# Key products taken by tile of x, row broadcasts by DMA, and the residual added by VectorE, in a hybrid attention layer

### What does this kernel compute?

```python
h = rmsnorm(x, norm1_g)
qa, ka, va, qb, kb, vb, qc, kc, vc, qd, kd, vd, fd = jnp.split(h @ w_in, offsets, axis=-1)
...                                     # four causal head groups A, B, C, D
mix = jnp.concatenate([from_heads(o_a), from_heads(o_b), from_heads(o_c), from_heads(o_d)], axis=-1)
x = x + group_rmsnorm(mix, mix_norm_g) @ w_out
h = rmsnorm(x, norm2_g)
x = x + (jax.nn.silu(h @ w_gate) * (h @ w_up)) @ w_down
return rmsnorm(x, final_g)
```

### Which lines change?

- The loads and splits of the two opening key pieces are interleaved with the tiles of x, and TensorE takes both pieces on each tile of x before it goes to the next. One warm-up product fewer.
- The mask row and the final gain come by DMA, each with its row repeated over the partitions, instead of by one-row products: the mask row after piece 6, the gain on ScalarE's queue behind the third chunk of gate and up.
- The vectors come on ScalarE's queue. The store of the bias rows goes from SyncE's queue to GpSimd's, so SyncE's later loads no longer stand behind it.
- The gates are turned by transposes instead of products with the identity.
- y isn't put into the down banks any more; VectorE adds it to the finished sum of each half, and ScalarE squares that sum.

```diff
-WARM_UP = 4
+WARM_UP = 3
...
+FIRST_LOADS = ((0, 0, (0, 1)), (1, 0, (2, 3)), (0, 1, ()), (1, 1, (4, 5, 6, 7)))
...
-    for p, half, tiles in ((0, 0, (0, 1, 2, 3)), (0, 1, (4, 5, 6, 7)), (1, 0, ()), (1, 1, ())):
+    for p, half, tiles in FIRST_LOADS:
         step("split_first", p, half)
         for k in tiles:
             step("split_x", k)
     for p in range(2):
         free(slot_of[p][0], ("raw", p))
-    step("keep_gain")
...
     step("turn_y", 0)
-    step("add_y", 0)
...
                 step("turn_y", 1)
-                step("add_y", 1)
                 step("square_y")
...
         step("drain_gu", c)
+        if c == 2:
+            step("load_gain")
...
-        gain_row, future_row, ones_row = flat(keys, 1, D_MODEL), keys[0:1, 2, :], q_rows[0:1, :]
+
+        gain_rows = keys[:, 0, :]
...
         y = keys[:, 3, :]
+        z_sum = y
...
-            load_first(0, 0)
-            sp.dma_start(vec[:], vectors).then_inc(vec_landed, 16)
-            for k in range(NK // 2):
-                load_x(k)
-            load_first(0, 1)
-            for k in range(NK // 2, NK):
-                load_x(k)
-            load_first(1, 0)
-            load_first(1, 1)
+            for p, half, tiles in FIRST_LOADS:
+                load_first(p, half)
+                for k in tiles:
+                    load_x(k)
             load(2)
...
-            for p in range(4, 8):
+            for p in range(4, 7):
                 load(p)
-            sp.wait_ge(rows_ready, 2)
-            sp.dma_start(bias_rows.ap(), rows).then_inc(rows_stored, 16)
+            sp.dma_start(valid, bass.AP(tensor=future.tensor, offset=0, ap=[[0, P], [1, SEQ]])).then_inc(future_landed, 16)
+            load(7)
             for p in (8, 9, 10):
                 load(p)
...
             pool.memset(minus_half[:], -0.5).then_inc(zeros_ready, 1)
-            pool.memset(ones_row, 1.0).then_inc(zeros_ready, 1)
...
+                elif e[0] == "table":
+                    pool.wait_ge(rows_ready, 2)
+                    pool.dma_start(bias_rows.ap(), rows).then_inc(rows_stored, 16)
...
-            act.dma_start(future_row, bass.AP(tensor=future.tensor, offset=0, ap=[[SEQ, 1], [1, SEQ]])).then_inc(row_landed, 16)
-            act.dma_start(gain_row, bass.AP(tensor=final_gain.tensor, offset=0, ap=[[D_MODEL, 1], [1, D_MODEL]])).then_inc(row_landed, 16)
+            act.dma_start(vec[:], vectors).then_inc(vec_landed, 16)
...
+                elif e[0] == "load_gain":
+                    act.wait_ge(scores_ready, PAIRS)
+                    for side in range(2):
+                        act.dma_start(gain_rows[side_rows(side), :],
+                                      bass.AP(tensor=final_gain.tensor, offset=side * SEQ, ap=[[0, OWN], [1, SEQ]]))\
+                            .then_inc(gain_landed, 16)
...
-                    act.wait_ge(*z_done(half))
-                    act.activation(unread_z[half], y_bank(half), ACT.Square,
+                    act.wait_ge(z_added, half + 1)
+                    act.activation(unread_z[half], z_sum[:, half_cols(half)], ACT.Square,
                                    accum_out=z_squares[:, half:half + 1]).then_inc(z_squared, 1)
...
-            dve.wait_ge(rows_spread, 1)
-            dve.tensor_copy(valid, spread_bank(0)).then_inc(future_kept, 1)
-
...
-                elif e[0] == "keep_gain":
-                    dve.wait_ge(rows_spread, 2)
-                    dve.tensor_copy(gain_rows[:], spread_bank(1)).then_inc(gain_kept, 1)
...
-                elif e[0] == "square_z" and e[1] == 0:
-                    cols = half_cols(0)
-                    dve.wait_ge(z_squared, 1)
-                    dve.tensor_tensor(z_gained[:, cols], y_bank(0), gain_rows[:, cols], ALU.mult).then_inc(z_gain_ready, 1)
+                elif e[0] == "square_z":
+                    half = e[1]
+                    cols = half_cols(half)
+                    dve.wait_ge(*z_done(half))
+                    dve.tensor_tensor(z_sum[:, cols], y_bank(half), y[:, cols], ALU.add).then_inc(z_added, 1)
+                    if half == 0:
+                        dve.wait_ge(z_added, 1)
+                        dve.wait_ge(gain_landed, 32)
+                        dve.tensor_tensor(z_gained[:, cols], z_sum[:, cols], gain_rows[:, cols], ALU.mult).then_inc(z_gain_ready, 1)
...
-                    dve.scalar_tensor_tensor(z[:, cols], y_bank(1), z_rstd[:], gain_rows[:, cols], ALU.mult,
+                    dve.scalar_tensor_tensor(z[:, cols], z_sum[:, cols], z_rstd[:], gain_rows[:, cols], ALU.mult,
                                              ALU.mult).then_inc(z_scaled[1], 1)
...
-            pe.wait_ge(zeros_ready, 3)
-            pe.wait_ge(row_landed, 32)
-            pe.matmul(spread_bank(0), ones_row, future_row, start=True, stop=True).then_inc(rows_spread, 1)
-            for side in range(2):
-                mm = pe.matmul(spread_bank(1)[side_rows(side), :], ones_row[:, 0:OWN], gain_row[:, side * SEQ:(side + 1) * SEQ],
-                               start=True, stop=True)
-            mm.then_inc(rows_spread, 1)
...
-            def first_keys(a):
-
-                p, bank = PIECE_AT["k", GROUP_D, a], bank_of(("project_k", GROUP_D, a))
-                for k in range(NK):
+            def first_keys():
+
+                units = [(0, 0), (0, 1), (1, 0), (1, 1)] + [(a, k) for k in range(2, NK) for a in range(2)]
+                for a, k in units:
+                    p, bank = PIECE_AT["k", GROUP_D, a], bank_of(("project_k", GROUP_D, a))
                     (hi, lo), (x_high, x_low) = weight(p, k * P, P), rows_of(k, 0, NT)
...
-                        mm = pe.matmul(ps[0:HEADS_D, TURN, t * P:(t + 1) * P], vals[:, 0, t, GROUP_COLS:V_COLS], ident,
-                                       start=True, stop=True)
+                        mm = pe.transpose(ps[0:HEADS_D, TURN, t * P:(t + 1) * P], vals[:, 0, t, GROUP_COLS:V_COLS], ident)
...
-                elif e[0] == "add_y":
-                    half = e[1]
-                    pe.wait_ge(y_kept, half + 1)
-                    pe.matmul(y_bank(half), ident, y[:, half_cols(half)], start=True, stop=False)
...
+                    if f == 0:
+                        pe.wait_ge(y_kept, half + 1)
                     wait_landed(pe, p)
                     pe.wait_ge(hidden_ready, f * P // GU + 1)
                     w = raw_piece(p)
-                    mm = own_rows(y_bank(half), hidden[:, f, :], w[:, cols], w[:, SEQ + cols.start:SEQ + cols.stop], False,
+                    mm = own_rows(y_bank(half), hidden[:, f, :], w[:, cols], w[:, SEQ + cols.start:SEQ + cols.stop], f == 0,
                                   f == FC - 1)
```

More of the change, by code:

```diff
@@ L523, in hybrid_layer @@
         rstd_row = sb("rstd_row", [P, SEQ])
-        gain_rows = sb("gain_rows", [P, SEQ])
         const = sb("const", [P, CONST_COLS])
@@ L593, in hybrid_layer @@
         sums_turned = sem("sums_turned")
[L594 to L597, removed]
+        future_landed = sem("future_landed")
+        gain_landed = sem("gain_landed")
         pick_landed = sem("pick_landed")
@@ L651, in hybrid_layer @@
         down_done = sem("down_done")
+        z_added = sem("z_added")
         z_squared = sem("z_squared")
@@ L762, in y_done @@
             return (out_done, 1) if half == 0 else (pieces_used, USED_AT[PIECE_AT["out", PAIRS - 1, 0]])
-        def spread_bank(row):
-            return ps[:, TURN + 1 if row == 0 else PROJ_BANKS[2], :]
         def z_done(half):
@@ L896, in _ @@
                 elif e[0] == "mask_bias":
-                    pool.wait_ge(future_kept, 1)
+                    pool.wait_ge(future_landed, 16)
                     mask = bias_of(1)
@@ L1121, in _ @@
                     dve.scalar_tensor_tensor(log_f, z_gate, 0.0, soft, ALU.min, ALU.subtract).then_inc(gate_step, 1)
-                    dve.wait_ge(zeros_ready, 5)
+                    dve.wait_ge(zeros_ready, 4)
                     dve.wait_ge(gate_step, 3)
@@ L1259, in first_keys @@
                     mm = pe.matmul(bank, hi, x_low, start=False, stop=k == NK - 1)
-                mm.then_inc(pieces_used, 1)
+                    if k == NK - 1:
+                        mm.then_inc(pieces_used, 1)
             for e in EVENTS:
@@ L1284, in _ @@
                 elif e[:2] == ("project_k", GROUP_D):
-                    first_keys(e[2])
+                    if e[2] == 0:
+                        first_keys()
                 elif e[0] in ("project_k", "project_vc"):
@@ L1299, in _ @@
                     wait_bank(pe, e)
-                    if (g, t) == (GROUP_D, 0):
-                        pe.wait_ge(gain_kept, 1)
                     for k in range(NK):
@@ L1342, in _ @@
                     pe.wait_ge(table_landed, 48)
-                    pe.wait_ge(future_kept, 1)
                     for part, (at, width) in enumerate(((0, SEQ), (SEQ, ROW - SEQ))):
```

### What did one profiled run look like?

The page is one execution under the profiler, slowest core; times in us unless marked ns, Lnnn a source line. Parts: engine busy times, 40 slices in busy tenths (PEclk is TensorE's granted clock), DMA queues, the critical chain, the costliest instruction groups (busy, mean ns, idle before and its releaser), DMA issues.

```text
span 194.4 us, 3399 instructions; the slowest of 8 cores (193.4 to 194.4 us)
## 1 busy us (share of the span) xinstructions
PE 186.5 (96%) x1358; PEld 126.5 (65%) x1358; DVE 56.0 (29%) x109; ACT 61.2 (31%) x130; POOL 41.3 (21%) x62
## 2 busy tenths in 40 slices
PE   7998999999999999999999999999999999999990
PEld 3276669989886999788879786533333333666660
DVE  0299340246995300601232411101021020200001
ACT  3486821358224615210256574240000000000011
POOL 3002000999999840100000111001000000000001
PEclk9969999999999999999999999999999999999999
DMA  4999969999999995395999999999999999999702
GB/s 93 288 312 297 328 179 274 303 249 298 316 343 344 346 338 174 111 292 169 269 310 308 294 375 325 312 332 362 328 311 336 336 314 318 343 355 334 228 3 54
DMA packets 17636, 54.42 MB, mean 280 GB/s; under 512 B 2710, under 2 KB 3130, under 8 KB 17620
## 3 DMA queue, kind: packets, MB, share of 16 engines
q1 hardware_dynamic: 16480, 52.96, 85.4%
q0 software_dynamic: 816, 0.84, 1.9%
q10 hardware_dynamic: 324, 0.40, 0.8%
HBM read 53.90 MB, written 0.29 MB: 279 GB/s over the span
## 4 chain that ended last, share of the span: by engine, by line
PE 57%; issue 30%; DMA 4%; SPq 3%; DVE 1%; POOL 1%; ACT 1%; POOLq 0%; ACTq 0%
PE ps L1231 12%; PE ps L1233 11%; PE ps L1232 11%; PE ps L1238 9%; DMA raw<-in_weights 4%; SPq L833 2%; PE ps L1361 2%; PE ps L1389 2%; PE ps L1376 2%; PE ps L1256 1%; PE ps L1257 1%; PE ps L1259 1%; PE ps L1269 1%; DVE w_lo L1075 1%; PE ps L1404 1%
## 5 line engine op out<-in xcount | busy, mean ns | idle before, releaser
L1239 PE MATMUL ps<-raw,h 128*64 128x128 f32 (+2 forms) x120 | 30.6, 400 | 0.0
L1238 PE MATMUL ps<-raw,h 128*64 128x128 f32 (+2 forms) x120 | 30.5, 400 | 0.0
L1231 PE MATMUL ps<-w_hi,h 128*128 128x256 f32 (+1 forms) x96 | 28.2, 294 | 0.0
L1232 PE MATMUL ps<-w_lo,h 128*128 128x256 f32 (+1 forms) x96 | 27.0, 281 | 0.0
L1233 PE MATMUL ps<-w_hi,h 128*128 128x256 f32 (+1 forms) x96 | 27.0, 281 | 0.0
L1238 PEld LDWEIGHTS ps<-raw,h 128*64 128x64 f32 x120 | 14.1, 137 | 12.6 <-issue 11.4
L801 DVE TENSOR_TENSOR w_lo<-raw,w_hi 128x1024 fp32r<-128x1024 f32 (+1 forms) x12 | 16.0, 1347 | 19.7 <-ACT w_hi L938 19.7
L1231 PEld LDWEIGHTS ps<-w_hi,h 128*128 128x128 f32 x96 | 18.1, 189 | 2.4 <-issue 2.2
L1232 PEld LDWEIGHTS ps<-w_lo,h 128*128 128x128 f32 x96 | 18.2, 189 | 0.0
L1233 PEld LDWEIGHTS ps<-w_hi,h 128*128 128x128 f32 x96 | 18.1, 189 | 0.0
L1231 PE MATMUL ps<-h,w_hi 128*128 128x512 f32 (+1 forms) x48 | 17.6, 366 | 0.0
(11 more groups left out here) (178 smaller groups left out, 357.9 us busy)
## 6 DMA issues: line engine op xcount, KB each, us to landing
raw<-in_weights SPq DMA_DIRECT2D x53, 512.0 KB, 16.9
tile_slots<-in_weights SPq DMA_DIRECT2D x16, 512.0 KB, 13.0
split_slots<-in_weights SPq DMA_DIRECT2D x15, 512.0 KB, 13.3
raw<-in_weights SPq DMA_DIRECT2D x11, 256.0 KB, 14.8
raw<-in_x_turned SPq DMA_DIRECT2D x8, 256.0 KB, 6.8
raw<-in_weights SPq DMA_DIRECT2D x2, 520.0 KB, 9.6
bias<-in_weights SPq DMA_DIRECT2D x2, 512.0 KB, 12.8
vals<-in_weights SPq DMA_DIRECT2D x2, 512.0 KB, 15.5
```

The costliest lines, as they stand in the source:

```text
L1231: pe.matmul(bank, a[0], b[0], start=first, stop=False)
L1232: pe.matmul(bank, a[0], b[1], start=False, stop=False)
L1238: pe.matmul(bank[side_rows(0), :], rows, low, start=start, stop=stop)
L1239: return pe.matmul(bank[side_rows(1), :], rows, high, start=start, stop=stop)
```

### How long did it take before?

| | before |
|---|---|
| median time of 3 runs | 196.08 us |
| the profiled execution's own time | 196.18 us |
| its span, slowest core | 194.4 us |
| TensorE busy | 186.5 us (96%) |
| ScalarE, VectorE, GpSimd busy | 61.2, 56.0, 41.3 us |
| moved by DMA | 54.42 MB, mean 280 GB/s |
| warm-up products | 1.31 to about 7.3 us |
| one-row products (lines 1220, 1222) | 7.26 to about 9.4 us |
| key products of group D (lines 1256 to 1259) | 9.76 to about 23.4 us |
| table of biases; first value tile starts | 23.38; 24.45 us |
| gates turned (line 1338) | 8 records, 42.0 to 43.0 us |
| last down product; last instruction | about 188.7; 194.4 us |

### What was expected?

The prediction took TensorE, busy 96% of the span, as the bound. 196.1 - 2.6 (opening) - 0.6 (identity products) - 0.4 (gates) + 0.5 (add at the end) = 193.0 us, range 191.5 to 195.3.

### Faster or slower?

About level: a run takes 0.25% more time than it did.

The changed kernel takes 196.56 us (median of 8 runs) where the kernel before takes 195.92 to 196.27 us: ratio 1.0025, 95% interval [1.0014, 1.0035]. It is slower by about 0.5 us. (On both sides some executions of 215 to 225 us, with one die at a lower clock, are left out of the ratio.)

A forecast was written before the change was run, and what follows sets the result against it.

The forecast's parts named there:

- TensorE bounds the kernel where the change acts: Whole kernel: TensorE, busy 96% of the span, sets the time, so only its earlier start, fewer products or end wait count.
- The first key product can start near 7.3 us: Opening: without the one-row products and the mask row's copy, the first key product starts near 7.3 us, not 9.76 us.
- The opening gains 2.6 us: Opening: a gain capped at about 3.0 us, counted as 2.6 us because half clock might return or lengthen.
- a cost of 0.4 us: Opening: gaps may bring back or lengthen TensorE's half clock (9.7 to 12.5 us before), so 2.6 us counted, not 3.0.
- The cap that the forecast named: Opening: the second value piece's low part ends at 22.98 us whatever TensorE does, capping the gain at about 3.0 us.
- The strongest way to the other side: Opening: shorter warm-up and idle stretches keep TensorE at half clock until about 19 us; gain used up, about 196.5 us.
- the forecast's own later terms: Behind the opening: identity products save 0.6 us, gates as transposes 0.4 us; the add at the end costs 0.5 us.
- The second identity product: Later part: the second identity product that added y goes, saving about 0.5 us.
- The first, which filled a wait: Later part: the first identity product that added y goes; it filled a wait, so perhaps 0.1 us is freed.
- The gates as transposes: Later part: turning the gates as transposes saves about 0.4 us of 0.95 us.
- The add by VectorE at the end: End: a VectorE add of 0.42 us plus hand-over between last product and square costs about 0.5 us.

### Why was the prediction wrong?

**The main cause.** The kernel is as fast as its slowest core, and the new opening has two kinds of cores. On four of eight the key products start at 6.1 to 7.5 us, and those cores end at 190.1 to 191.0 us, where all eight ended at 193.4 to 194.4 us before. On the other four, one of each pair of neighbours, the first weights are ready only at 6.3 to 7.1 us. TensorE has run out of warm-up products by then, stands idle, and is then granted half clock, 1.2 GHz, for 6.8 us; those cores end at 194.0 to 194.7 us. Both halves of this were undone, on another chip, where the changed kernel stood at 0.9993 of the kernel before and that one takes 204.6 us. With six warm-up products instead of three no core fell to half clock in the opening and the time was 0.6% lower. With the 13.5 KB load of the vectors (the norms' gains and other small constants) back between the first weights and the first tile of x, no core was late and the time was 0.7% lower. With both it was 1.1% lower, which is 2.3 us.

**TensorE bounds the kernel where the change acts:** right on the first chip. There each core's end moved with its opening, from 3.3 us earlier to 1.4 us later, and the later parts changed the span by no more than 0.8 us beside it. On the second chip it holds less well: in the kernel before with only the vectors' load moved, the late cores finished their keys about 1 us later than the first chip's cores do, and the time stayed the same (1.0006).

**The first key product can start near 7.3 us, since the one-row products and VectorE's copy no longer stand before it:** right for four cores (6.1 to 7.5 us), wrong for the four that set the time (8.6 to 9.8 us). I took the 4.5 us at which the split of the first weights began in the old trace as given. The change issues the first x tile at 1.18 instead of 1.65 us, and it removes work that had hidden a late landing from the start of the keys. The move of the vectors' load was not among the terms at all. The Trainium skill, in "HBM Reference", Specifications (TRN2), says that the two cores of a pair share the bandwidth of one memory domain. The trace agrees only so far as one core of each pair is the late one, with 108 GB/s from 2 to 4 us where its neighbour has 186. A full memory is not what the trace shows: the two got 294 GB/s together then, and 784 GB/s from 12 to 14 us. Why it is one whole core of the pair, and why the small load in between evens it out, no run shows.

**The opening gains 2.6 us: this is the step that failed.** The term measured as a loss of 1.05 us on the slowest core (the product that needs the second value piece starts at 27.04 instead of 25.99 us), while on the four early cores that product ran at 22.3 to 23.0 us, where before it ran at 25.1 to 26.0 us over the eight cores. For half clock the forecast allowed a cost of 0.4 us. Half clock lasted 3.4 us before and 6.8 us after. An estimate of what that costs: key products start every 0.43 us at half clock and every 0.23 us at full clock, so 6.8 us put TensorE back by 3.2 us, and 3.4 us by 1.6 us.

The idle stretch of 1.93 us before the keys was new. In "TensorE: Matmul & The Clock Gate", What's actually happening, the Trainium skill has it that the low clock is the resting state and activity releases the full one; the trace agrees, as six warm-ups kept all eight cores at full clock and three left every late core at half. It is no simple rule of one idle stretch, though. With four warm-ups, one late core kept full clock behind 2.02 us of idle and another lost it behind 1.70 us, and with the vectors' load moved back, three cores that were not late lost it behind 0.65 to 0.98 us.

The cap that the forecast named, the low part of the second value piece (22.98 us before, 23.43 us on core 7 after), did not bind there: TensorE came 3.6 us behind it. Nor was it fixed: on core 2 it ended at 21.34 us.

**The strongest way to the other side** was half clock until about 19 us, through the shorter warm-up and idle stretches, so that the opening gains nothing, for 196.5 us. The mechanism is half of what happened: half clock there was, though it ended at 17.7 us, and the late landing was not in it. That the number is off by only 0.1 us is luck. With the forecast's own later terms (1.0 us saved, 0.5 us lost) an opening that gains nothing gives 195.6 us; in fact the opening lost 1.05 us and the later parts saved 0.75 us. It was left outside the range (191.5 to 195.3 us) although the old trace showed half clock on five of eight cores already, behind an idle stretch of 0.38 us on the slowest, and I had read it on one.

**Behind the opening the terms held, one of them by more than forecast.** The second identity product: 0.5 forecast, 0.43 us measured. The first, which filled a wait: 0.1 forecast, nothing. The gates as transposes: 0.4 forecast, 0.62 us measured, since the next product now starts 0.35 instead of 0.97 us after the first of them, on all eight cores. The add by VectorE at the end: +0.5 forecast, +0.49 us. Another 0.17 us on the slowest core comes from eight transposes that the change doesn't touch: they take 1.00 us where they wait for ScalarE's probabilities and 0.83 us where they don't, and in the kernel before both kinds of core are found. Without that, and with an unchanged opening, the kernel would be some 0.6 us faster, by this sum; that was not run.

### What carries over to other kernels?

Where all cores start at once and the slowest counts, read the opening on every core, not on the one that was slowest before; a product or a copy that looks like pure cost may be hiding a spread in landing times. When warm-up work is cut, compare its end with the latest first operand over all cores. Three spare products put back the last key product of the early cores by about 0.7 us, which cost nothing, as those cores don't set the time; an idle stretch of 1.93 us was followed by 6.8 us at half clock on a core that does. And moving even a 13.5 KB load to another queue changes when its neighbours are issued; look at who lands late.

### What was unexpected of the hardware?

- With the first tile of x issued right behind the first weights, one core of each pair of neighbours, and never both, had its first weights late, in all seven traces of kernels with that order (28 of 28 pairs; the split began at 5.98 to 7.84 us on the late core). With the vectors' load between them none had, in the three traces of kernels with that order: the split of the first weights began at 3.4 to 5.2 us on all 24 cores. Which of the pair is late changes from run to run. Whether it is x's earlier issue or the load on ScalarE's queue that does it was not tested apart.
- On the second chip the granted clock went to 0.81 at 15 to 17 us on every core with six warm-ups and the vectors' load on SyncE's queue. In the kernel before with that load on ScalarE's queue it did so at 22 to 23 us on six cores and not before 30 us on two. So an earlier start may be paid back in part by an earlier fall there, and the 2.3 us may understate what the two causes cost on the first chip. The Trainium skill, "TensorE: Matmul & The Clock Gate", Seeing it yourself, tells of a peak-current limit that takes a die to 13/16 of its clock once three of its cores run dense matmuls. The 0.81 of the second chip agrees with that figure. The first chip doesn't agree with the condition: with all eight cores at work its granted clock was 1.00 from 20 to 186 us, in the kernel before and in the changed one.
